# Attention input projections in split one-pass products, and decode tokens of three projections in four column groups of plain fp32

**Trace summary.** How to read it: one execution, slowest core, us unless ns; L and a number is a source line. 1 busy time by engine, 2 the same in 40 slices (tenths; PEclk the granted TensorE clock), 3 DMA queues, 4 the chain that set the end, 5 groups by cost and what they waited for, 6 DMA issues and landing times. The chain is left out here.

```text
span 2137.2 us, 35746 instructions
## 1 busy us (share of the span) xinstructions
PE 1976.7 (92%) x13231; PEld 1434.7 (67%) x13231; DVE 800.2 (37%) x1869; ACT 658.6 (31%) x1448; POOL 104.1 (5%) x250
## 2 busy tenths in 40 slices
PE   5999978898999899999999999699999699998998
PEld 3776435444345655566777777599987599997776
DVE  2000225454111166753444444411114545445344
ACT  2111000132000376753443443311114345455232
POOL 0000000000000000002111110000000011110000
PEclk8999999999999599999999999699999799999999
DMA  7444110474611120005656663222223032323221
GB/s 284 170 159 157 40 41 16 129 235 179 185 60 42 25 63 2 2 31 188 193 186 189 199 196 122 81 72 80 80 78 121 21 99 79 98 79 94 87 74 65
DMA packets 189411, 229.67 MB, mean 107 GB/s; under 512 B 21639, under 2 KB 142412, under 8 KB 189011
## 3 DMA queue, kind: packets, MB, share of 16 engines
q1 hardware_dynamic: 180350, 198.92, 28.8%
q0 software_dynamic: 8960, 29.37, 4.4%
HBM read 212.72 MB, written 23.85 MB: 111 GB/s over the span
## 5 line engine op out<-in xcount | busy, mean ns | idle before, releaser
L218 PE MATMUL ps<-h_high,up_split_weights 128*128 128x272 f32 x1408 | 235.9, 290 | 7.1 <-DVE h_low L206 7.1
L218 PEld LDWEIGHTS ps<-h_high,up_split_weights 128*128 128x128 f32 x1408 | 199.7, 190 | 7.2 <-issue 7.2
L256 PE MATMUL ps<-weights,h_fm 128*128 128x512 f32 (+1 forms) x400 | 173.3, 594 | 1.9 <-DVEq L1334 1.9
L2404 PE MATMUL ps<-ffn_out_split_weights,ffn_out_split_lhs 128*128 128x512 f32 (+1 forms) x660 | 156.7, 398 | 9.2 <-DVE ffn_out_split_lhs L2466 9.2
L1502 PE MATMUL ps<-dc_segments_fm,cmp_w_sb 64*128 64x128 f32 x2048 | 147.1, 283 | 0.2 <-DVE dc_segments_fm L1541 0.2
L2404 PEld LDWEIGHTS ps<-ffn_out_split_weights,ffn_out_split_lhs 128*128 128x128 f32 (+1 forms) x660 | 114.5, 175 | 48.4 <-DVE ffn_out_split_weights L178 9.4
L218 PE MATMUL ps<-h_low,up_split_weights 128*128 128x272 f32 x704 | 145.9, 289 | 0.0
L256 PEld LDWEIGHTS ps<-weights,h_fm 128*128 128x128 f32 (+1 forms) x400 | 68.8, 174 | 105.6 <-issue 105.6
L1502 PEld LDWEIGHTS ps<-dc_segments_fm,cmp_w_sb 64*128 64x128 f32 x2048 | 124.7, 187 | 21.1 <-issue 21.1
L617 PE MATMUL ps<-h_fm,weights 128*128 128x272 f32 x512 | 123.7, 401 | 1.7 <-ACTq L672 1.7
L1622 POOL DMA_DIRECT2D weights<-in_cache_cmp_kv x112 | 60.2, 537 | 1219.9 <-issue 1219.9
(11 more groups left out here) (451 smaller groups left out, 3016.5 us busy)
## 6 DMA issues: line engine op xcount, KB each, us to landing
slc_pages<-in_cache_slc_kv SPq DMA_DIRECT2D x256, 128.0 KB, 2.2
weights<-in_cache_cmp_kv POOLq DMA_DIRECT2D x112, 256.0 KB, 3.7
weights<-in_w_in SPq DMA_DIRECT2D x13, 2048.0 KB, 7.9
weights<-in_w_up SPq DMA_DIRECT2D x44, 512.0 KB, 4.9
ada_rest_weights<-in_w_ada SPq DMA_DIRECT2D x16, 1024.0 KB, 7.4
mlstm_fm_then_residual<-in_state_C SPq DMA_DIRECT2D x8, 1024.0 KB, 6.2
out_s_C<-c_new SPq DMA_DIRECT2D x8, 1024.0 KB, 8.6
win_rows<-in_cache_win_kv SPq DMA_DIRECT2D x16, 512.0 KB, 3.6
```

The lines of the kernel that those rows point to most:

```text
L218: last = pe.matmul(out(half), a[:, k, c0:c0 + P], b[:, k, half * HALF:(half + 1) * HALF], start=k == 0 and n == 0, stop=k == KT - 1 and n ...
L256: last = pe.matmul(ps[0:rows(t), (at + t) % 5, 0:width], lhs[:, k, cols(t)], w[:, k, c0:c0 + width], start=k == 0, stop=k == ktiles - 1)
L2404: last = pe.matmul(s.ps[0:rows(t), t, :], x[:, k, cols(t)], w[:, k, :], start=k0 + k == 0 and term == 0, stop=k0 + k == ktiles - 1 and ter ...
```

**Old kernel.**

| what | value |
|---|---|
| median of 3 runs | 2142.97 us |
| the three runs | 2145.74, 2141.89, 2142.97 us |
| span of the profiled execution | 2137.2 us |
| TensorE matmul busy | 1976.7 us, 92% of the span |
| TensorE weight load busy | 1434.7 us, 67% |
| VectorE busy | 800.2 us, 37% |
| ScalarE busy | 658.6 us, 31% |
| matmuls of the attention input projection | 508.4 to 693.9 us of the span |
| matmuls of the output projection | 1604.8 to about 1663.4 us |
| matmuls of the down projection | 1970.1 to about 2130.5 us |

**Task.**

```python
h = rmsnorm(x, g_pre_mix) * (1.0 + sc_m) + sh_m
mq, mk, mv, mo, mi, mf, aq, akv, ag, ga, gb = split_in_proj(h @ w_in + b_in)
q = rope(aq.reshape(B, T, A_HEADS, A_HEAD_DIM), pos)          # aq 1024 columns
kv = akv.reshape(B, T, 3, 2, A_KV_HEADS, A_HEAD_DIM)          # akv 1536 columns
gates = jax.nn.sigmoid(ag).reshape(B, T, A_HEADS, 3)          # ag 48 columns
...
mixed = jax.nn.sigmoid(ga) * (hm @ w_branch_m) + jax.nn.sigmoid(gb) * (ha @ w_branch_a)
x = x + gt_m * rmsnorm(mixed @ w_out, g_post_mix)
h = rmsnorm(x, g_pre_ffn) * (1.0 + sc_f) + sh_f
f, conv_new = conv_ffn(h, conv_prev, w_up, conv_w, conv_b, w_down)
x = x + gt_f * rmsnorm(f, g_post_ffn)
```

**Modification.** In `block_attention_in` the prompt tiles are multiplied as in `block_project`: each chunk is cut into four pieces of two k-tiles, ScalarE writes the high part, VectorE the rest, and TensorE adds three fp32r products. The decode tile is multiplied in plain fp32 from the unsplit weights, ahead of the prompt tiles: its 32 tokens are the stationary side, and the 512 columns are taken as four quarters of 128 that go to the output partitions 0, 32, 64 and 96. A chunk's load now waits for the split and the decode product of the chunk that was in its half. The rotation is done chunk by chunk, in smaller pieces. In `block_project` the decode tile leaves the split products and is multiplied in the same four quarters, part by part, ahead of the prompt tiles; its squares are summed from the four quarters, and its rows are stored first instead of last. Some tensors are allocated elsewhere.

```diff
     WIDE = D + 6 * G * AD
+    CHUNKS, PIECES, QUARTERS = 5, 4, 4
+    PER = KT // PIECES
     with ExitStack() as ctx:
-        sb = lambda name, shape: ctx.enter_context(nc.sbuf_tensor(name, shape, F32))
+        sb = lambda name, shape, dt=F32: ctx.enter_context(nc.sbuf_tensor(name, shape, dt))
         sem = lambda name: s.semaphore(name)
         bias = sb("attention_bias", [P, WIDE + 48])
         wg = sb("branch_gate_weights", [P, KT, 48])
         rope = sb("rope_table", [P, TILES, 2 * ROPE])
-
-        tmp = s.hat[:].rearrange("p k n -> p (k n)")[:, 0:4 * PT_ * AH * ROPE].rearrange("p (k t h d) -> p k t h d", k=4, t=PT_, h=AH)
+        high, low = [sb(f"attention_h_{n}", [P, KT, SEQ], F32R) for n in ("high", "low")]
+        w_parts = sb("attention_split_weights", [P, 2, 2, PER * 512], F32R)
+        tmp = s.carry[:, KT * TOK:KT * TOK + 512].rearrange("p (k n) -> p k n", k=4)
         small_in, tm_free, tm_done, step, gate_sum, gated, kv_ready = [sem(n) for n in (
             "c1_small_in", "c1_tm_free", "c1_tm_done", "c1_step", "c1_gate_sum", "c1_gated", "c1_kv_ready")]
+        h_cut, h_split, w_cut, w_split, w_used, raw_used = [sem("c1_" + n) for n in (
+            "h_cut", "h_split", "w_cut", "w_split", "w_used", "raw_used")]
         block = ctx.enter_context(nc.Block())
         names = ("cmp", "slc", "win")
+        quarter = lambda j: slice(DEC * j, DEC * (j + 1))
+        before = list(ring.uses)
+
+        def await_chunk(eng, c):
+            eng.wait_ge(ring.loaded[c % 2], 16 * (before[c % 2] + c // 2 + 1))
+
+        def raw_piece(n):
+            return ring.buf[n // PIECES % 2][:, PER * 512 * (n % PIECES):PER * 512 * (n % PIECES + 1)]
 
         @block.sync
         def _(sp):
@@ -1296,8 +1309,9 @@
                                      a["cmp_w1"][0, kv, STRIDE * half:STRIDE * (half + 1)].rearrange("s d e -> d s e")).then_inc(s.small_in, 16)
             sp.dma_start(s.pe_rows[:], a["cmp_pe"][0].rearrange("x s d -> (x s) d")).then_inc(s.small_in, 16)
             sp.dma_start(s.w2[:], a["cmp_w2"][0].rearrange("x e f -> e x f")).then_inc(s.small_in, 16)
-            for c in range(2, 5):
-                ring.load(sp, c % 2, matrix(w_in, O_AQ + 512 * c), after=(tm_done, TILES * (c - 1)))
+            for c in range(2, CHUNKS):
+                sp.wait_ge(w_split, PIECES * (c - 1))
+                ring.load(sp, c % 2, matrix(w_in, O_AQ + 512 * c), after=(raw_used, c - 1))
...
-            for c in range(5):
-                ring.await_load(pe, c % 2)
-                tm_units(pe, s.ht, ring.view(c % 2), s.ps, tm_free, tm_done, TILES * c)
+            for c in range(CHUNKS):
+                await_chunk(pe, c)
+                pe.wait_ge(tm_free, TILES * c + 1)
+                raw = ring.view(c % 2)
+                for k in range(KT):
+                    for j in range(QUARTERS):
+                        last = pe.matmul(s.ps[quarter(j), PT_, 0:P], s.ht[:, k, SEQ:TOK], raw[:, k, P * j:P * (j + 1)],
+                                         start=k == 0, stop=k == KT - 1)
+                last.then_inc(raw_used, 1)
+                for q in range(PIECES):
+                    n = PIECES * c + q
+                    pe.wait_ge(w_split, n + 1)
+                    wh, wl = [w_parts[:, n % 2, x, :].rearrange("p (k n) -> p k n", k=PER) for x in range(2)]
+                    for t in range(PT_):
+                        if q == 0:
+                            pe.wait_ge(tm_free, TILES * c + t + 2)
+                        for m in range(PER):
+                            k = PER * q + m
+                            if c == 0 and t == 0:
+                                pe.wait_ge(h_split, k + 1)
+                            for term, (x, w) in enumerate(((high, wh), (high, wl), (low, wh))):
+                                last = pe.matmul(s.ps[:, t, :], x[:, k, cols(t)], w[:, m, :],
+                                                 start=k == 0 and term == 0, stop=k == KT - 1 and term == 2)
+                        if q == PIECES - 1:
+                            last.then_inc(tm_done, 1)
+                        elif t == PT_ - 1:
+                            last.then_inc(w_used, 1)
+                pe.wait_ge(tm_done, PT_ * (c + 1))
+                pe.sem_inc(w_used, 1)
             pe.wait_ge(small_in, 48)
-            tm_units(pe, s.ht, wg, s.ps, tm_free, tm_done, TILES * 5, width=48)
+            for n, t in enumerate((PT_, *range(PT_))):
+                pe.wait_ge(tm_free, TILES * CHUNKS + n + 1)
+                for k in range(KT):
+                    last = pe.matmul(s.ps[0:rows(t), t, 0:48], s.ht[:, k, cols(t)], wg[:, k, :], start=k == 0, stop=k == KT - 1)
+                last.then_inc(tm_done, 1)
 
         @block.scalar
         def _(act):
+
+            def cut(n):
+                if n % PIECES == 0:
+                    await_chunk(act, n // PIECES)
+                if n >= 2:
+                    act.wait_ge(w_used, n - 1)
+                act.copy(w_parts[:, n % 2, 0, :], raw_piece(n)).then_inc(w_cut, 1)
+
+            def cut_rows(k):
+                act.copy(high[:, k, :], s.ht[:, k, 0:SEQ]).then_inc(h_cut, 1)
+
+            cut(0)
+            cut_rows(0)
+            cut_rows(1)
+            cut(1)
+            for k in range(2, KT):
+                cut_rows(k)
+            for n in range(2, PIECES * CHUNKS):
+                cut(n)
...
+            def rest(n):
+                dve.wait_ge(w_cut, n + 1)
+                dve.tensor_tensor(w_parts[:, n % 2, 1, :], raw_piece(n), w_parts[:, n % 2, 0, :], ALU.subtract).then_inc(w_split, 1)
+
+            def rest_rows(k):
+                dve.wait_ge(h_cut, k + 1)
+                dve.tensor_tensor(low[:, k, :], s.ht[:, k, 0:SEQ], high[:, k, :], ALU.subtract).then_inc(h_split, 1)
 
             def evacuate(c, t):
+                dve.wait_ge(tm_done, PT_ * c + t + 1)
+                if c < 2:
+
+                    split = lambda ap: ap.rearrange("p (g h d) -> p g h d", g=2, h=R)
+                    out = s.q_tm[:, t, 512 * c:512 * (c + 1)].rearrange("p (h g d) -> p g h d", g=2, h=R)
+                    return dve.tensor_tensor(out, split(s.ps[:, t, :]), split(bias[:, 512 * c:512 * (c + 1)]), ALU.add)
+                return dve.tensor_tensor(s.kv[:, t, 512 * (c - 2):512 * (c - 1)], s.ps[:, t, :], bias[:, 512 * c:512 * (c + 1)], ALU.add)
+
+            def evacuate_decode(c):
+                dve.wait_ge(raw_used, c + 1)
+                for j in range(QUARTERS):
+                    at = 512 * c + P * j
+                    if c < 2:
+                        split = lambda ap: ap.rearrange("p (h d) -> p h d", h=2)
+                        whole = s.q_tm[0:DEC, PT_, 512 * c:512 * (c + 1)].rearrange("p (h g d) -> p g h d", g=2, h=R)
+                        out = whole[:, j // 2, 2 * (j % 2):2 * (j % 2) + 2, :]
+                        last = dve.tensor_tensor(out, split(s.ps[quarter(j), PT_, 0:P]), split(bias[0:DEC, at:at + P]), ALU.add)
+                    else:
+                        last = dve.tensor_tensor(s.kv_dec[:, at - D:at - D + P], s.ps[quarter(j), PT_, 0:P], bias[0:DEC, at:at + P], ALU.add)
+                last.then_inc(tm_free, 1)
+
+            def evacuate_gates(n, t):
                 r = rows(t)
-                dve.wait_ge(tm_done, TILES * c + t + 1)
-                width = 512
-                if c < 2:
-
-                    split = lambda ap: ap.rearrange("p (g h d) -> p g h d", g=2, h=R)
-                    out = s.q_tm[0:r, t, 512 * c:512 * (c + 1)].rearrange("p (h g d) -> p g h d", g=2, h=R)
-                    return dve.tensor_tensor(out, split(s.ps[0:r, t, :]), split(bias[0:r, 512 * c:512 * (c + 1)]), ALU.add)
-                elif c < 5:
-                    out = s.kv[0:r, t, 512 * (c - 2):512 * (c - 1)] if t < PT_ else s.kv_dec[:, 512 * (c - 2):512 * (c - 1)]
-                else:
-                    out, width = s.branch_gates[0:r, t, :], 48
-                return dve.tensor_tensor(out, s.ps[0:r, t, 0:width], bias[0:r, 512 * c:512 * c + width], ALU.add)
+                dve.wait_ge(tm_done, PT_ * CHUNKS + n + 1)
+                return dve.tensor_tensor(s.branch_gates[0:r, t, :], s.ps[0:r, t, 0:48], bias[0:r, WIDE:WIDE + 48], ALU.add)
 
...
+            def rotate_chunk(c):
                 dve.wait_ge(tm_free, TILES * (c + 2))
-                if c == 1:
-                    q = s.q_tm[:].rearrange("p t (h d) -> p t h d", d=AD)
-                    link(rotate(q[:, 0:PT_, :, 0:ROPE], q[:, 0:PT_, :, ROPE:2 * ROPE], P, range(PT_), AH))
-                    link(rotate(q[0:DEC, PT_:TILES, :, 0:ROPE], q[0:DEC, PT_:TILES, :, ROPE:2 * ROPE], DEC, [PT_], AH))
-                elif 2 <= c < 5:
+                if c < 2:
+                    q = s.q_tm[:, :, 512 * c:512 * (c + 1)].rearrange("p t (h d) -> p t h d", d=AD)
+                    for tiles in ((0, 1), (2, 3)):
+                        part = q[:, tiles[0]:tiles[-1] + 1]
```

(136 more changed lines are left out.)

41 lines of the change are left out of this document (19 added, 22 removed).

**After the run.** Change in run time: -2.6%.

The changed kernel took 2086.89 us (median of four runs, 2084.62 to 2089.42) against 2144.35 us before (four runs, 2141.89 to 2146.61). The ratio is 0.9735, with a 95% interval of 0.9721 to 0.9749: faster by 57 us.

A forecast was written before the change was run, and what follows sets the result against it. TensorE was taken to bound all three stages, with loads setting a floor in the attention stage. Attention minus 29 us, output and down projections together minus 16, tail about unchanged: minus 45, giving 2098 us, range 2080 to 2117.

The forecast's parts named there:

- The cost of the split form: Attention input projection, prompt share: 480 split matmuls at 0.227 us, 109 us, replace 160 plain ones, 137 us.
- The load queue as a floor: Attention input projection: third chunk, issued at 564.3 us behind compression weights, lands at 572.5; TensorE idles 13 us.
- the small records of the decode tile at 0.06 us each: Attention input, output and down projections: 320, 128 and 352 records cost 19, 8 and 21 us.
- The slower rival: Small records cost 0.151 us each; attention stage gains only 15 us, projections lose 34: 2162 us; chance of slower 0.04.
- The 3 us allowed for a lower clock after the wait: Attention input projection: after TensorE idles for the third chunk, a lower granted clock costs 3 us.

**Why the prediction came out right, and which of its terms missed.**

The forecast was 2098 us with a range of 2080 to 2117 us; 2086.89 us were measured, 57 us less than before where 45 us were forecast. Part of this is luck: the three stages that the change touches gave 65 us, which alone would have made some 2079 us, just below the range. An error of 22 us in one term was in part made up by 11 us that the other stages lost, which the forecast did not have.

- **The main cause of the gain.** A matmul whose stationary side has 32 decode tokens cost as much time as one with 128 tokens (16 records of a chunk, 0.43 us each, 6.9 us). The change cuts it into four quarters that go to four groups of 32 output partitions ("column groups") and run at the same time: the same product now takes 1.95 us. With all quarters sent to one group in the attention input projection and the output projection, it took 7.15 us and the kernel 2110.1 us, 24 us more by the ratios; with two groups, 3.69 us and 2092.65 us. With the output and down projections as before the change the kernel took 2116.08 us, so the new form of the decode tile there is worth 29 us. Not all of that is the groups: the tile also went from three split products to one in plain fp32, which gave 1.5 of the 8.4 us of the output projection, as its stage took 75.0 us before, 73.5 us with one group and 66.6 us with four. For the down projection the two parts were not run apart. The second cause is the split form of the prompt tiles in the attention input projection: taken back alone it cost 12 us by the medians and 15 us by the ratios. The Trainium skill, "TensorE: Matmul & The Clock Gate", in "Why this matters for your kernels", has outputs at different 32-partition offsets land in distinct column groups, as a way to run small matmuls concurrently; the traces agree, with 0.109, 0.054 and 0.027 us per record for one, two and four groups.
- **The cost of the split form (right).** The prediction took 0.227 us per one-pass matmul of 512 columns from the down projection, against 0.86 us in plain fp32. In the new block three of them take 0.68 us from start to start. The splits of ScalarE and VectorE stayed hidden: TensorE waited 0.9 us for them once.
- **The load queue as a floor (right).** The prediction said that the third chunk would be issued only after the compression weights and that TensorE would idle 13 us; it idled 15.8 us. The two chunks ahead were done 2 us sooner than forecast, and the load landed 8.5 us after its issue instead of 8. With the chunk loads put ahead of the window copy and the compression weights in the SyncE queue the wait was gone, and the kernel took 2069.74 us: 17 us less by the medians, 14 us by the ratios, 16.3 us in the block itself.
- **The step that missed: the small records of the decode tile at 0.06 us each, "19, 8 and 21 us" in the three stages.** They cost 0.027 us, so 9, 3 and 10 us. Of the 26 us too much, some 22 counted, as the share of the first two of five weight chunks went into the wait for the third. The estimate was drawn from a row of 64 records in 4.30 us with two groups, read as 0.066 us each (by starts it is 0.064), and lowered only to 0.06 for four. Both halves of that were off: the row ran partly at a granted clock of 0.69, and the same instructions take 3.66 us at 1.0, 0.054 us each; and twice as many groups halved it again. That four groups come near to a fourth of the time stood in the prediction's own row of 16 records of 512 columns in 1.92 us: 0.12 us each, against 0.43 us one after the other. Its reason for going higher, that the work per record is small at 128 columns, did not hold.
- **The slower rival, 2162 us.** It had the small records overlap no better than those of the gate product, 80 records in 12.1 us, 0.151 us each; they took 0.027 us. That row, too, was taken where the clock had gone from 1.0 to 0.62 and 0.50. Its loss of 34 us in the projections does not follow from its own terms: 480 records at 0.151 us less the 41 us of split matmuls that go are 32 us.
- **Small terms.** The 3 us allowed for a lower clock after the wait were 1.3. The gate product behind the chunks shrank by some 3.5 us, which no term had: the clock fell later in it (0.79 in its last 3 us, against 0.62 and 0.50 before). This is not a steady gain: with only the two projections put back, and so the same code here, it took 11.1 us, against 8.8 us.
- **Where the rest went.** The touched stretches forecast minus 45 and gave minus 65 us; the medians moved by 57. In the pair of profiles the untouched stretches lost 11 us, mostly in two places that differ by 6 and 10 us among kernels with the same code there. In the longer of the two the kernel before was faster than every kernel with the change, by 2.7 us at least, so a part may come with the change; this stays open.

**What to carry to other kernels.**

A product whose stationary side has 32 columns can be cut along the moving side into four and placed at output partitions 0, 32, 64 and 96: here that made it 3.5 times cheaper (6.9 to 1.95 us), in plain fp32, and in the two later projections it took the tile's features off the splitting engines. When a stage gets faster, look up when its next load can be issued at all: here 16 of the 54 us that the attention stage could save were spent behind loads that nobody needed yet, and issuing the chunk loads ahead of them brought them back. Before a duration is taken from a row, read the granted clock of that very stretch; two of the rows used here were at a lower clock, and one was a sixth too long for it.

**What the runs showed of the hardware.**

- Column groups scaled without loss here, at the full granted clock and with 128 moving columns of fp32: 0.109, 0.054 and 0.027 us per record for one, two and four groups, issued in turn.
- The SyncE queue was held for 50 us by eight loads of 256 KB behind an 8 MB copy; with the chunk loads in front of them, and so issued only at 580.5 us, the same eight took 16.06 us to issue. With the copy issued right ahead of them again, at 573.73 us, they took 53.01 us. How long an issue held the queue thus depended on the data still ahead of it. The Trainium skill, "DMA: Bandwidth & Descriptors", in "Queues, rings and completion order", has descriptors consumed in ring order on each DMA engine; the landing of a chunk 35.3 us after its issue behind that copy, against 7.6 to 10.3 us with the copy behind it, agrees.
